# A packed triangular inverse in an encoder block: fill behind its products, level masks on VectorE, row factors by direction

## The chip, the cores and the metric

The kernel runs on the 8 cores of one Trainium2 chip. Each core computes 64 of the 512 tokens of the output, and there is no exchange between cores: every core recomputes what it needs of the whole sequence. The metric is the device time of the slowest core in microseconds (us). The time before is the median of three runs.

## The reference, cut to what matters

The reference is one layer of an encoder (512 tokens, width 1024). What the change touches is its bidirectional gated delta rule: 4 heads of 128, chunks of 64 tokens, one scan per direction. Within a chunk it needs the inverse of a unit triangular matrix:

```python
decay = jnp.exp(jnp.where(tri, g[..., :, None] - g[..., None, :], -jnp.inf))
kb, vb = k * beta[..., None], v * beta[..., None]
a = jnp.where(strict, jnp.einsum('bhncd,bhnjd->bhncj', kb, k) * decay, 0.0)
t_inv = lax.linalg.triangular_solve(eye + a, eye, left_side=True, lower=True, unit_diagonal=True)
u = t_inv @ vb
w = t_inv @ (kb * jnp.exp(g)[..., None])
```

Around it stand a projection of the normalised input (`q`, `k`, `v`, a gated convolution's three inputs, an output gate, two branch gates), the merge `w_o`, a squared-ReLU MLP (`w_ff1`, `w_ff2`), a gated per-layer input (`w_ple_gate`, `w_ple_proj`) and a final norm. All is float32.

## The kernel before, in words

**Order of the work.** One list, SCHEDULE, is written by `make_schedule` (from line 179). Each engine's program walks through this list and emits its own part of each step, so the list sets the order on every engine. `fill(n)` moves the next n units of projection work from the list `dense` into the schedule; `upto(step)` moves all of it up to a step. A unit is `("kv", i, k)`, one of 8 slices of the k or v projection tile i (6 matmuls of 264 columns), or `("unit", j, k)`, one slice of a projection job j for the core's own 64 tokens (two matmuls of 512 columns side by side), or `("halo", j, r)` for the neighbouring tokens that a convolution needs. Jobs in order: q and c, q's halo, b and x, their halo, z, wa, ga, gd, then (after the scan) wd, pp, wo, f1 (four jobs), f2, pg.

**Stages.** First the input is normalised and the k tiles 0 to 3 are projected, convolved (`kv_conv`) and turned to tokens (`tokens`). In the kv tile 4 stand `decay` (cumulated gates by matmul, then exp on ScalarE) and `coefficients` (the spread of beta over rows and directions, group 0 on VectorE, group 1 on GpSimd, multiplied into the decays). `kk` forms k k^T for both groups, `key_factors` and `make_k` scale it, and `seed` masks level 0. Then comes the packed inverse. Four blocks of two chunks and one extra set (the own chunk in the other direction) times 4 heads are 20 sets, in two groups of 10. Each set is kept as four 32 by 32 blocks, one on each quarter of the partitions, so that a product over a set is four matmuls of 32 by 32 (function `blocks`, matmul at line 785). Levels 0 to 4 are `grow` and, from level 1, `join` (which has two products); then `cross` and `cross2` link the halves. A level's masked blocks are made by `level_masked` (lines 568 and 570), level 0 on VectorE, levels 1 to 5 on GpSimd inside `seed`. VectorE copies the result of a `grow` out of PSUM (L1466), ScalarE those of a `join` (L1145, L1147). A step `(what, g, l)` is followed by `fill(INVERSE_FILL)`, one unit, so that TensorE has work while a product is copied out. A join of both groups is 320 matmul records, a grow of both 160: a float32 matmul leaves two records, a kv unit's matmul one.

After the inverse, `maps`, `links` and `base` build the map of each chunk, and `step` scans through seven chunks with `fill(SCAN_FILL)` between steps. `own_out`, `o_norm` and `o_turn` make the core's own result, whose job wd (`w_dn_out`) starts the last stretch of jobs to the end.

**Queues.** Weights come as 67 slabs of 1 MB in the order of use through slots: five in ring_a, six in ring_b, two in ring_c, one in a_wide. SyncE issues each load when its slot is free, in order (L638). Slots of ring_a are free from the start and, after the k and v weights are split (`split`), again; those of ring_b when the last kv tile is projected (they share memory with the normalised input); ring_c after `links`, a_wide after scan step 4. The lines that matter most:

```python
START_FILL, INVERSE_FILL, MAPS_FILL, SCAN_FILL = 3, 1, 1, 3
...
    upto(("kv_conv", H))
    s += [("key_lengths",), ("scan_columns",), ("decayed_keys",)]
    fill(START_FILL)
    for l in range(GROW):
        for what in ("grow", "join") if l else ("grow",):
            for g in range(GROUPS):
                s.append((what, g, l))
                fill(INVERSE_FILL)
```

`key_lengths` (L1403 to L1406, a square root on ScalarE and four small operations) and `scan_columns` (17 small operations) run on VectorE ahead of the first grow's copy; `decayed_keys` (four operations at L1736) on GpSimd.

Of the kernel before, what the change touches and what calls it, by code (L numbers as in the profile page):

```python
# [15 lines left out]
ALU = mybir.AluOpType  # L16
# [4 lines left out]
P = 128  # L21
# [4 lines left out]
H = 4  # L26
# [147 lines left out]
START_FILL, INVERSE_FILL, MAPS_FILL, SCAN_FILL = 3, 1, 1, 3  # L174
# [4 lines left out]
def make_schedule():  # L179
# [6 lines left out]
              4: {1: [("decay", 0), ("decay", 1), ("coefficients", 0), ("coefficients", 1)]}}  # L186
# [31 lines left out]
    def upto(st):  # L218
        while st in dense:
            s.append(dense.pop(0))  # L220
# [5 lines left out]
    upto(("kv_conv", H))  # L226
    s += [("key_lengths",), ("scan_columns",), ("decayed_keys",)]
    fill(START_FILL)
    for l in range(GROW):
        for what in ("grow", "join") if l else ("grow",):  # L230
            for g in range(GROUPS):
                s.append((what, g, l))
                fill(INVERSE_FILL)
    for what in ("cross", "cross2"):
        for g in range(GROUPS):
            s.append((what, g))
            fill(INVERSE_FILL)
# [66 lines left out]
def encoder_block(nc, x_in, x_own, p_own, stream, cols_in, masks_in, out):  # L304
    with ExitStack() as ctx:
# [27 lines left out]
        k_cols = sb("k_cols", [P, 6, NB * H])  # L333
# [72 lines left out]
        off_c = c_lin[:, A_N:A_N + GROW * Q].rearrange("p (l n) -> p l n", l=GROW)  # L406
        n_c = [by_set(lin[:, i * X_N:(i + 1) * X_N]) for lin in (z_lin, a_lin) for i in range(LEVELS // 2)]
# [154 lines left out]

        def level_masked(eng, l):

            half, m = (slice(0, Q), mask_c[:, :, l, :]) if l < GROW else (slice(Q, C), None)
            m = m[:, 0:NB] if l < GROW else dir_c[:, :, half]
            m_back = mask_c[:, NB, l, :] if l < GROW else inc_c[1][:, half]
            eng.tensor_tensor(n_c[l][:, 0:NB * H].rearrange("p (b h) n -> p b h n", b=NB), a_all[:, :, :, half],
                              m.unsqueeze(2).broadcast_to([P, NB, H, Q]), ALU.mult)
            return eng.tensor_tensor(n_c[l][:, NB * H:], a_all[:, 0, :, half],  # L570
                                     m_back.unsqueeze(1).broadcast_to([P, H, Q]), ALU.mult)
# [38 lines left out]

        def factors(eng, g, link):

            b_of, f_of = (beta[:, g * GB:(g + 1) * GB, d * H:(d + 1) * H] for d in (1, 0))
            eng.tensor_tensor(y[:, g], over(f_of, C), spread_over(inc_c[0]), ALU.mult)
            link(eng.tensor_tensor(ax[:, g], over(b_of, C), spread_over(inc_c[1]), ALU.mult))
            return eng.tensor_tensor(y[:, g], y[:, g], ax[:, g], ALU.add)
# [55 lines left out]
        def _(pe):  # L672
# [78 lines left out]
            def decay(g):  # L751

                pe.wait_ge(gx_s[g], DIRS)
                if g == 0:
                    pe.wait_ge(bac_s, 1)
                else:
                    pe.wait_ge(ecol_s, 1)
                for d in range(DIRS):
                    gates = flat(gate_x[d][:, g])
                    for x in range(2):  # L760
                        for t in range(4):
                            last = mm(bank(g, GH)[quarter(t), :, quarter(x)], strict[d][:, quarter(t)],  # L762
                                      gates[:, :, quarter(x ^ t % 2)], start=d + x == 0, stop=d + x == 2)
                last.then_inc(dsum_s, 1)

            def kk(g):
                pe.wait_ge(dexp_s, g + 1)
                pe.wait_ge(silu_s, H)

                def keys(i, t):  # L770
                    at = (g * GB + i // H) * P + t * Q
                    return k_t[:, i % H, at:at + Q]
# [292 lines left out]
        def _(act):  # L1065
# [206 lines left out]
            def final():  # L1272
# [6 lines left out]
                     "maps": maps, "base": base, "step": state_made, "o_norm": o_norm, "evac": evac, "row_norm": row_norm, "finish": finish, "final": final}  # L1279
# [6 lines left out]
        def _(dve):  # L1286
# [101 lines left out]
            def key_factors():  # L1388

                dve.wait_ge(ksq_s, NB * H)  # L1390
                sq, inv_sq, minus = k_cols[:, 0, :], k_cols[:, 4, :], k_cols[:, 5, :]
# [3 lines left out]
                link(V.tensor_scalar(minus, inv_sq, -1.0, None, ALU.mult))  # L1395
                for d in range(DIRS):
                    V.tensor_tensor(c1[:, :, d, :], beta[:, :, d * H:(d + 1) * H],
                                    inv_sq.rearrange("p (c h) -> p c h", c=NB), ALU.mult)
# [37 lines left out]
            def coefficients(g):  # L1436

                if g == 0:
                    dve.wait_ge(beta_s, 1)
                    dve.wait_ge(dsum_s, g + 1)  # L1440
                    factors(V, g, link).then_inc(coef_s[g], 1)
                dve.wait_ge(coef_s[g], 1)
                dve.wait_ge(dexp_s, g + 1)
                V.tensor_tensor(a_t[:, g], a_t[:, g], y[:, g], ALU.mult).then_inc(kdec_s[g], 1)

            def kk(g):
                dve.wait_ge(kk_s[g], 1)
                dve.wait_ge(kdec_s[g], 1)
                link(V.tensor_tensor(flat(a_t[:, g]), bank(g, GH), flat(a_t[:, g]), ALU.mult))

            def make_k(g):

                minus = k_cols[:, 5, :].rearrange("p (b h) -> p b h", b=NB)[:, g * GB:(g + 1) * GB]
                link(V.tensor_tensor(a_t[:, g], a_t[:, g], over(minus, C), ALU.mult))

            def seed():
# [4 lines left out]
                V.tensor_tensor(xt_c, n_c[0], ident32[:].unsqueeze(1).broadcast_to([P, SH, Q]), ALU.add).then_inc(seed_s, 1)  # L1461

# [203 lines left out]
            def final():  # L1666
# [5 lines left out]
                for i in range(2):  # L1672
# [6 lines left out]
                     "coefficients": coefficients, "kk": kk, "make_k": make_k,  # L1679
                     "seed": seed, "grow": grow, "cross": cross, "cross2": cross2, "maps": maps,  # L1680
# [8 lines left out]
        def _(pool):  # L1689
# [34 lines left out]
            def seed():  # L1724

                pool.wait_ge(seed_s, 2)
                pool.wait_ge(maskc_s, 1)
                for l in range(1, LEVELS):
                    level_masked(G, l).then_inc(n_s, 1)

            def decayed_keys():

                pool.wait_ge(scol_s, 1)
                pool.wait_ge(kcopy_s, H)
                for b in range(NB):
                    G.tensor_tensor(k_run[:, b], k_tok[:, b], over(run[:, 2, b, :], P), ALU.mult).then_inc(krun_s, 1)  # L1736

# [6 lines left out]

            def coefficients(g):
                if g == 1:
                    pool.wait_ge(beta_s, 1)
                    pool.wait_ge(dsum_s, g + 1)
                    factors(G, g, link).then_inc(coef_s[g], 1)
# [17 lines left out]
            def halo_make():  # L1767
# [10 lines left out]
            parts = {"squares": squares, "split": split, "compact_masks": compact_masks, "seed": seed, "decayed_keys": decayed_keys,  # L1778
                     "coefficients": coefficients, "spread": spread, "halo_make": halo_make, "finish": finish}
# [132 lines left out]
```

## Time and profile before

| what | value |
|---|---|
| median of the three runs | 389.61 us (385.82 to 390.23) |
| the profiled execution | 383.68 us |
| its span on the slowest core (core 3) | 381.9 us |
| spans of the other cores | 371.5 to 380.7 us |
| busy: TensorE, VectorE, ScalarE, GpSimd | 301.3, 116.1, 99.3, 49.0 us |
| DMA | 74.93 MB, mean 196 GB/s |
| granted TensorE clock, mean | 0.907 |

The span runs from the first to the last instruction of the slowest core; the profiled execution's own time has 1.8 us around it. A busy time is the union of an engine's instructions, and the time of a matmul is modelled at its end, so short matmuls on different quarters overlap. The span cut into 40 equal slices, by the page's row for DMA, shows loads at the start, hardly any between 30% and 43% of the span, and a stream near its full rate from 45% to 92%. A line such as L785 is that of a helper, so its rows hold many steps.

### The profile page before, as it was taken

What the parts mean: (1) busy time and instruction counts of PE and PEld (TensorE: products, weight loads), DVE (VectorE), ACT (ScalarE), POOL (GpSimd) and SP (SyncE); (2) the same over time, 40 slices, a digit from 0 to 9 for tenths busy, and PEclk for the clock granted to TensorE, in tenths of its full rate; (3) what the DMA queues carried; (4) which work ended last, traced back from release to release, by engine and by line L of the source; (5) the groups of instructions that cost most, each with busy time, mean ns of one, the idle gap of its engine ahead of it and who ended that gap; (6) DMA issues with size and microseconds to landing.
All of it is one profiled execution on the core that took longest, in us unless ns stands there. A gap on an engine that the chain in (4) does not pass through costs nothing.

```text
span 381.9 us, 9618 instructions; the slowest of 8 cores (371.5 to 381.9 us)
## 1 busy us (share of the span) xinstructions
PE 301.3 (79%) x4398; PEld 191.6 (50%) x4398; DVE 116.1 (30%) x243; ACT 99.3 (26%) x206; POOL 49.0 (13%) x49
## 2 busy tenths in 40 slices
PE   0779989771858758777999899998889999575863
PEld 0769887660747647642546475553334333121233
DVE  1843576667222121132332721221111000000114
ACT  4722587243041020200232111152121120000132
POOL 0750242637300000010000040000000000000000
PEclk9976996986796898868999999999999999999985
DMA  7996130120003000049975395999999999999800
GB/s 198 314 328 149 71 113 0 25 92 0 6 3 113 5 3 5 3 152 320 347 308 199 148 358 172 320 319 333 326 354 343 343 348 348 348 319 335 352 2 27
DMA packets 15577, 74.93 MB, mean 196 GB/s; under 512 B 3632, under 2 KB 6320, under 8 KB 7088
## 3 DMA queue, kind: packets, MB, share of 16 engines
q1 hardware_dynamic: 15536, 74.31, 57.4%
q8 instruction: 35, 0.57, 0.6%
q14 instruction: 6, 0.05, 0.0%
HBM read 74.04 MB, written 0.26 MB: 195 GB/s over the span
## 4 chain that ended last, share of the span: by engine, by line
PE 63%; DVE 12%; DMA 11%; issue 8%; ACT 4%; SPq 1%; DVEq 0%; ACTq 0%
PE dense L996 24%; DMA ring_b<-stream 9%; PE extra L785 8%; PE dense L708 5%; PE dense L709 3%; PE dense L710 3%; DMA xn<-x_in 2%; PE dense L1036 2%; DVE n_lo L1307 2%; PE extra L887 2%; PE extra L854 2%; PE extra L897 2%; PE extra L827 1%; PE extra L762 1%; PE extra L721 1%
## 5 line engine op out<-in xcount | busy, mean ns | idle before, releaser
L708 PE MATMUL dense<-n_hi,kv_hi 128*128 128x264 f32 x128 | 45.9, 359 | 15.9 <-DVE kv_lo L522 12.9
L709 PE MATMUL dense<-n_lo,kv_hi 128*128 128x264 f32 x128 | 41.4, 323 | 0.1
L710 PE MATMUL dense<-n_hi,kv_lo 128*128 128x264 f32 x128 | 41.1, 321 | 0.0
L708 PEld LDWEIGHTS dense<-n_hi,kv_hi 128*128 128x128 f32 x128 | 28.7, 224 | 18.2 <-DVE kv_lo L522 13.1
L785 PE MATMUL extra<-ring_c 32*32 32x32 f32 x1440 | 18.7, 207 | 14.4 <-issue 14.4
L996 PE MATMUL dense<-ring_b,k_t 128*64 128x512 f32 x80 | 28.9, 596 | 1.0 <-issue 1.0
L709 PEld LDWEIGHTS dense<-n_lo,kv_hi 128*128 128x128 f32 x128 | 29.1, 227 | 0.5 <-issue 0.4
L710 PEld LDWEIGHTS dense<-n_hi,kv_lo 128*128 128x128 f32 x128 | 29.0, 227 | 0.0
L996 PE MATMUL dense<-ring_a,k_t 128*64 128x512 f32 x72 | 25.0, 595 | 2.0 <-ACT conv_t L1208 1.0
L996 PE MATMUL dense<-ring_b,k_tok 128*64 128x512 f32 x56 | 21.6, 596 | 4.9 <-DMA ring_b<-stream 4.9
L785 PEld LDWEIGHTS extra<-ring_c 32*32 32x32 f32 x1440 | 16.6, 119 | 17.1 <-issue 15.9
L1208 ACT ACTIVATE conv_t<-dense 128x512 f32<-128x512 f32 x12 | 7.2, 599 | 68.1 <-PE dense L996 63.7
L996 PE MATMUL dense<-ring_b,n_own 128*64 128x512 f32 x64 | 22.5, 609 | 0.0
L996 PE MATMUL dense<-ring_a,n_own 128*64 128x512 f32 x72 | 21.9, 675 | 0.0
L996 PE MATMUL dense<-ring_a,k_tok 128*64 128x512 f32 x48 | 19.2, 600 | 2.3 <-DMA ring_a<-stream 2.3
L1641 DVE TENSOR_TENSOR h_t<-h_t,dense 128x256 f32<-128x256 f32 x4 | 1.7, 417 | 48.6 <-PE dense L1036 48.6
L996 PEld LDWEIGHTS dense<-ring_a,k_t 128*64 128x64 f32 x72 | 7.6, 137 | 14.0 <-issue 12.8
L785 PE MATMUL extra<-ring_c,z_wide 32*32 32x32 f32 x320 | 4.7, 213 | 12.2 <-DVE ring_c L1466 8.8
L1036 PEld LDWEIGHTS dense<-masks,conv_t 128*128 128x128 f32 x56 | 6.2, 146 | 15.2 <-issue 6.5
L996 PEld LDWEIGHTS dense<-ring_b,k_tok 128*64 128x64 f32 x56 | 6.3, 137 | 15.0 <-issue 8.3
L1145 ACT ACTIVATE ring_c<-extra 128x320 f32<-128x320 f32 x8 | 3.5, 438 | 39.2 <-PE extra L785 39.2
L1036 PE MATMUL dense<-masks,conv_t 128*128 128x128 f32 x56 | 9.6, 297 | 5.0 <-ACT conv_t L1205 2.9
(309 smaller groups left out, 518.6 us busy)
## 6 DMA issues: line engine op xcount, KB each, us to landing
ring_a<-stream SPq DMA_DIRECT2D x28, 1024.0 KB, 14.1
ring_b<-stream SPq DMA_DIRECT2D x28, 1024.0 KB, 14.3
ring_c<-stream SPq DMA_DIRECT2D x7, 1024.0 KB, 13.2
a_wide<-stream SPq DMA_DIRECT2D x3, 1024.0 KB, 17.1
xn<-x_in SPq DMA_DIRECT2D x4, 528.0 KB, 9.1
ring_a<-stream SPq DMA_DIRECT2D x2, 512.0 KB, 9.3
masks<-masks_in SPq DMA_DIRECT2D x1, 800.0 KB, 12.6
h_t<-x_own SPq DMA_DIRECT2D x1, 256.0 KB, 12.4
```

The lines of the kernel that those rows point to most:

```text
L708: mm(o, kv_hi[:, i % 2, w], n_hi[:, k, t], start=first_k, stop=False)
L709: mm(o, kv_hi[:, i % 2, w], n_lo[:, k, t], start=False, stop=False)
L710: last = mm(o, kv_lo[:, i % 2, w], n_hi[:, k, t], start=False, stop=last_k)
L721: last = mm(extra[half(e), 0, b * 16:(b + 1) * 16], xn[:, k, at:at + C], cols[:, C_W16 + k * 16:C_W16 + (k + 1) * 16], start=k + b == 0, s ...
L785: last = mm(compact_bank(at)[quarter(t ^ out_of), i - g * GS, :], lhs(i, quarter(t)), rhs(i, quarter(t)), start=True, stop=True)
L854: last = mm(at_head(at, half(e))(h), lhs[half(e), b * H + h, :], rhs[half(e), b, h, :], start=True, stop=True)
L887: last = mm(step_bank(n, h), k_tok[half(e), b, h, :], v_tok[half(e), b, h, :], start=h % 2 == 0, stop=n == 0 and h % 2 == 1)
L897: last = mm(step_bank(n, h), step_map[n][:, h, :], states[(n - 1) % 2][:, h, :], start=False, stop=h % 2 == 1)
L996: last = mm(dense[half(e), j % 2, :], x, weights(*at), start=first_k, stop=last_k)
L1036: last = nc.tensor.transpose(turned(j)[:, i * P:(i + 1) * P], src, ident)
L1208: A(tok_sb[:, j % 2, :], dense[:, j % 2, :], ACT.Copy).then_inc(evac_s, 1)
L1307: V.scalar_tensor_tensor(n_lo[:, k, :], xn[:, k, :], gain(k), n_hi[:, k, :].bitcast(F32), ALU.mult, ALU.subtract).then_inc(nlo_s, 1)
```

## The change

- The own set's dead half is left out: for the sets of the extra direction only two of the four quarter products are formed (`blocks`).
- `kk` and `decay` read both halves of the moving operand in one matmul, with the second half first on the odd quarters (`own_half_first`), instead of one matmul for each half.
- The spread of beta (`coefficients`, `factors`) goes. `key_factors` makes negative row factors by direction instead (`minus_c1`), `make_k` multiplies by these, and writes the own set apart (`a_own`).
- Levels 1 to 5 are masked on VectorE, each as a step of its own behind the grow of the level before. `decayed_keys` moves from GpSimd to ScalarE, behind the join of level 2. `key_lengths` and `scan_columns` move behind the first grow.
- Two units of fill stand behind every product of the inverse, four at its start, two in a scan step.

```diff
-START_FILL, INVERSE_FILL, MAPS_FILL, SCAN_FILL = 3, 1, 1, 3
+START_FILL, INVERSE_FILL, MAPS_FILL, SCAN_FILL = 4, 2, 1, 2
...
-              4: {1: [("decay", 0), ("decay", 1), ("coefficients", 0), ("coefficients", 1)]}}
+              4: {1: [("decay", 0), ("decay", 1)]}}
...
     s += [("key_factors",), ("make_k", 0), ("make_k", 1), ("seed",)]
-    upto(("kv_conv", H))
-    s += [("key_lengths",), ("scan_columns",), ("decayed_keys",)]
     fill(START_FILL)
     for l in range(GROW):
         for what in ("grow", "join") if l else ("grow",):
             for g in range(GROUPS):
                 s.append((what, g, l))
                 fill(INVERSE_FILL)
+                if l == 0 and g == 0:
+                    s += [("key_lengths",), ("scan_columns",)]
+            if what == "grow":
+                s.append(("level", l + 1))
+        if l == 2:
+            s.append(("decayed_keys",))
...
+        def own_half_first(m, h):
+            halves = m.rearrange("p i (x n) -> p i x n", x=2)
+            return halves[:, :, ::-1] if h else halves
...
-                    for x in range(2):
-                        for t in range(4):
-                            last = mm(bank(g, GH)[quarter(t), :, quarter(x)], strict[d][:, quarter(t)],
-                                      gates[:, :, quarter(x ^ t % 2)], start=d + x == 0, stop=d + x == 2)
+                    for t in range(4):
+                        last = mm(bank(g, GH)[quarter(t)].rearrange("p i (x n) -> p i x n", x=2), strict[d][:, quarter(t)],
+                                  own_half_first(gates, t % 2), start=d == 0, stop=d == 1)
...
-                    for x in range(2):
-                        for t in range(4):
-                            last = mm(bank(g, GH)[quarter(t), i, quarter(x)], keys(i, t), keys(i, t ^ x), start=True,
-                                      stop=True)
+                    for t in range(4):
+                        keys = k_t[:, i % H:i % H + 1, (g * GB + i // H) * P + t // 2 * C:][:, :, 0:C]
+                        last = mm(bank(g, GH)[quarter(t), i:i + 1].rearrange("p i (x n) -> p i x n", x=2),
+                                  keys[:, 0, quarter(t % 2)], own_half_first(keys, t % 2), start=True, stop=True)
...
-                    for t in range(4):
+                    for t in range(4) if i < NB * H else (2, 3):
                         last = mm(compact_bank(at)[quarter(t ^ out_of), i - g * GS, :], lhs(i, quarter(t)),
                                   rhs(i, quarter(t)), start=True, stop=True)
...
+            def decayed_keys():
+                act.wait_ge(scol_s, 1)
+                act.wait_ge(kcopy_s, H)
+                act.wait_ge(dsum_s, GROUPS)
+                for b in range(NB):
+                    for h in range(H):
+                        last = A(k_run[:, b, h, :], k_tok[:, b, h, :], ACT.Copy, scale=run[:, 2, b, h:h + 1])
+                    last.then_inc(krun_s, 1)
...
+                for d in range(DIRS):
+                    last = V.tensor_tensor(minus_c1[:, d], c1[:, :, d, :], over(small_cols(C_ROW + d * NB, NB), H), ALU.mult)
+                link(last)
+                link(V.scalar_tensor_tensor(minus_c1[:, DIRS], minus_c1[:, 0], -1.0, minus_c1[:, 1], ALU.mult,
+                                            ALU.subtract))
+                link(V.tensor_scalar(minus_c1[:, 0, 0, :], c1[:, 0, 1, :], -1.0, None, ALU.mult))
...
-                link(V.tensor_tensor(a_t[:, g], a_t[:, g], over(minus, C), ALU.mult))
+                if g == 0:
+                    link(V.tensor_tensor(a_own, a_t[:, 0, 0], over(minus_c1[:, 0, 0, :], C), ALU.mult))
+                link(V.tensor_tensor(a_t[:, g], a_t[:, g], over(minus_c1[:, DIRS, g * GB:(g + 1) * GB, :], C), ALU.mult))
...
+            def level(l):
+                level_masked(V, l).then_inc(n_s, 1)
```

## Rows read from the trace of the kernel before

**Rows 1.** Stretches: length; busy PE, PEld, DVE, ACT, POOL; granted clock, DMA share, GB/s
```profile
95.85:169.60 73.75, 52.59 (x2366) 45.65 (x2366) 14.05 (x25) 13.54 (x26) 4.35 (x9) 0.82 0.09 29
169.60:187.30 17.70, 15.70 (x74) 5.39 (x72) 4.51 (x7) 3.21 (x6) 0.00 (x0) 0.86 1.00 317
187.30:222.90 35.60, 33.66 (x318) 20.52 (x318) 16.73 (x46) 8.60 (x27) 0.53 (x1) 1.00 0.66 253
222.90:251.80 28.90, 28.90 (x167) 16.27 (x168) 6.31 (x11) 5.57 (x12) 4.05 (x6) 1.00 0.80 272
251.80:264.90 13.10, 11.79 (x74) 6.59 (x72) 3.27 (x10) 5.31 (x15) 0.00 (x0) 1.00 0.99 331
264.90:316.30 51.40, 48.30 (x254) 18.98 (x254) 6.07 (x16) 9.27 (x15) 0.00 (x0) 1.00 1.00 343
316.30:356.40 40.10, 29.61 (x121) 8.94 (x120) 0.69 (x1) 0.60 (x1) 0.00 (x0) 1.00 0.99 339
```

**Rows 2.** Chain that ended last, late part: start us, us, what
```profile
282.14 7.06 PE dense L996 x32
...
352.73 3.66 PE dense L996 x14
```

**Rows 3.** The same chain, in the inverse
```profile
109.22 1.61 issue
...
122.80 0.48 issue
...
165.89 1.84 issue
```

**Rows 4.** Three short stretches, columns as in Rows 1
```profile
106.88:109.22 2.34, 2.32 (x127) 2.02 (x127) 0.25 (x1) 1.75 (x4) 0.00 (x0) 1.00 0.02 7
...
67.64:71.48 3.84, 3.84 (x34) 3.69 (x30) 1.94 (x2) 1.55 (x2) 3.50 (x3) 1.00 0.00 0
122.00:126.00 4.00, 3.52 (x149) 3.29 (x138) 0.00 (x0) 0.88 (x2) 0.00 (x0) 0.50 0.01 4
```

**Rows 5.** The page: busy by engine, a DMA queue (packets, MB), a load's time to landing
```profile
PE 301.3 (79%) x4398; PEld 191.6 (50%) x4398; DVE 116.1 (30%) x243; ACT 99.3 (26%) x206; POOL 49.0 (13%) x49
...
q8 instruction: 35, 0.57, 0.6%
...
ring_a<-stream SPq DMA_DIRECT2D x28, 1024.0 KB, 14.1
```

**Rows 6.** SyncE in order of time: start us, us, what, count
```profile
165.14 4.90 SPq L638 DMA_DIRECT2D ring_b<-stream  x6
```

**Rows 7.** Groups by line and shape: count, busy us, mean ns, idle before
```profile
L1115 ACT ACTIVATE junk<-k_tok 128x128 f32<-128x128 f32 x16 | 4.8, 299 | 0.1
...
L762 PE MATMUL extra<-yx,masks 128*32 128x256 f32 x64 | 5.0, 480 | 0.0
...
L777 PE MATMUL extra<-k_t 128*32 128x32 f32 x256 | 2.8, 198 | 2.0 <-issue 2.0
```

**Rows 8.** In order of time, from key_factors to level 1
```profile
78.90 0.18 DVE L1392 TENSOR_SCALAR k_cols<-k_sq 128x16 f32<-128x16 f32 x1 [1.83 <-ACT junk L1115]
...
81.23 0.69 DVE L568 TENSOR_TENSOR z_wide<-ring_c 128x512 f32<-128x512 f32 x1
81.84 0.28 DVE L570 TENSOR_TENSOR z_wide<-ring_c 128x128 f32<-128x128 f32 x1
...
85.34 1.64 DVE L1339 SCALAR_TENSOR_TENSOR conv_t<-sq_x,cols,conv_t 128x512 f32<-128x512 f32 x1
...
94.08 1.23 DVE L522 TENSOR_TENSOR kv_lo<-ring_a,kv_hi 128x1024 fp32r<-128x1024 f32 x1
...
95.85 1.29 PE L785 MATMUL extra<-ring_c,z_wide 32*32 32x32 f32 x80 [8.81 <-DVE ring_c L1466]
```

**Rows 9.** In order of time, from the own norm to w_dn
```profile
257.58 0.42 DVE L1576 TENSOR_TENSOR own_x<-o_t,masks 64x256 f32<-64x256 f32 x1
...
264.36 0.48 DVE L1581 SCALAR_TENSOR_TENSOR w_end<-extra,cols,z_silu 128x256 f32<-128x256 f32 x1 [4.96 <-PE extra L827]
```

More of the change, by code:

```diff
@@ L332, in encoder_block @@
         c1 = sb("c1", [P, NB, DIRS, H])
-        k_cols = sb("k_cols", [P, 6, NB * H])
+        k_cols = sb("k_cols", [P, 5, NB * H])
+        minus_c1 = sb("minus_c1", [P, DIRS + 1, NB, H])
         k_sq = sb("k_sq", [P, NB * H])
@@ L406, in encoder_block @@
         off_c = c_lin[:, A_N:A_N + GROW * Q].rearrange("p (l n) -> p l n", l=GROW)
+        a_own = c_lin[:, C_SPARE + SETS * GROW * Q:C_SPARE + SETS * GROW * Q + HC].rearrange("p (h n) -> p h n", h=H)
         n_c = [by_set(lin[:, i * X_N:(i + 1) * X_N]) for lin in (z_lin, a_lin) for i in range(LEVELS // 2)]
@@ L569, in level_masked @@
                               m.unsqueeze(2).broadcast_to([P, NB, H, Q]), ALU.mult)
-            return eng.tensor_tensor(n_c[l][:, NB * H:], a_all[:, 0, :, half],
+            return eng.tensor_tensor(n_c[l][:, NB * H:], a_own[:, :, half],
                                      m_back.unsqueeze(1).broadcast_to([P, H, Q]), ALU.mult)
@@ L609, in tiles @@
             return a[:, i * H:(i + 1) * H, :]
[L611 to L616, printed above, removed]
         block = ctx.enter_context(nc.Block())
@@ L768, in kk @@
                 pe.wait_ge(silu_s, H)
-                def keys(i, t):
-                    at = (g * GB + i // H) * P + t * Q
-                    return k_t[:, i % H, at:at + Q]
                 for i in range(GH):
-                    for x in range(2):
-                        for t in range(4):
-                            last = mm(bank(g, GH)[quarter(t), i, quarter(x)], keys(i, t), keys(i, t ^ x), start=True,
-                                      stop=True)
+                    for t in range(4):
+                        keys = k_t[:, i % H:i % H + 1, (g * GB + i // H) * P + t // 2 * C:][:, :, 0:C]
+                        last = mm(bank(g, GH)[quarter(t), i:i + 1].rearrange("p i (x n) -> p i x n", x=2),
+                                  keys[:, 0, quarter(t % 2)], own_half_first(keys, t % 2), start=True, stop=True)
                 last.then_inc(kk_s[g], 1)
@@ L1278, in _ @@
                      "gate_sums": gate_sums, "key_lengths": key_lengths, "decay": decay, "join": join, "cross": cross,
-                     "maps": maps, "base": base, "step": state_made, "o_norm": o_norm, "evac": evac, "row_norm": row_norm, "finish": finish, "final": final}
+                     "decayed_keys": decayed_keys, "maps": maps, "base": base, "step": state_made, "o_norm": o_norm, "evac": evac, "row_norm": row_norm, "finish": finish, "final": final}
             for what, *at in SCHEDULE:
@@ L1390, in key_factors @@
                 dve.wait_ge(ksq_s, NB * H)
-                sq, inv_sq, minus = k_cols[:, 0, :], k_cols[:, 4, :], k_cols[:, 5, :]
+                sq, inv_sq = k_cols[:, 0, :], k_cols[:, 4, :]
                 V.tensor_scalar(sq, k_sq[:], EPS, None, ALU.add).then_inc(ksum_s, 1)
@@ L1394, in key_factors @@
                 link(V.reciprocal(inv_sq, sq))
-                link(V.tensor_scalar(minus, inv_sq, -1.0, None, ALU.mult))
                 for d in range(DIRS):
-                    V.tensor_tensor(c1[:, :, d, :], beta[:, :, d * H:(d + 1) * H],
-                                    inv_sq.rearrange("p (c h) -> p c h", c=NB), ALU.mult)
+                    last = V.tensor_tensor(c1[:, :, d, :], beta[:, :, d * H:(d + 1) * H],
+                                           inv_sq.rearrange("p (c h) -> p c h", c=NB), ALU.mult)
+                link(last)
+                for d in range(DIRS):
+                    last = V.tensor_tensor(minus_c1[:, d], c1[:, :, d, :], over(small_cols(C_ROW + d * NB, NB), H), ALU.mult)
+                link(last)
+                link(V.scalar_tensor_tensor(minus_c1[:, DIRS], minus_c1[:, 0], -1.0, minus_c1[:, 1], ALU.mult,
+                                            ALU.subtract))
+                link(V.tensor_scalar(minus_c1[:, 0, 0, :], c1[:, 0, 1, :], -1.0, None, ALU.mult))
             def key_lengths():
@@ L1434, in spread @@
                                 .broadcast_to([P, GB, H, C]), ALU.mult).then_inc(gx_s[g], 1)
[L1436 to L1444, printed above, removed]
             def kk(g):
                 dve.wait_ge(kk_s[g], 1)
-                dve.wait_ge(kdec_s[g], 1)
+                dve.wait_ge(dexp_s, g + 1)
                 link(V.tensor_tensor(flat(a_t[:, g]), bank(g, GH), flat(a_t[:, g]), ALU.mult))
             def make_k(g):
-                minus = k_cols[:, 5, :].rearrange("p (b h) -> p b h", b=NB)[:, g * GB:(g + 1) * GB]
-                link(V.tensor_tensor(a_t[:, g], a_t[:, g], over(minus, C), ALU.mult))
+                if g == 0:
+                    link(V.tensor_tensor(a_own, a_t[:, 0, 0], over(minus_c1[:, 0, 0, :], C), ALU.mult))
+                link(V.tensor_tensor(a_t[:, g], a_t[:, g], over(minus_c1[:, DIRS, g * GB:(g + 1) * GB, :], C), ALU.mult))
             def seed():
@@ L1678, in _ @@
                      "key_factors": key_factors, "key_lengths": key_lengths, "scan_columns": scan_columns, "spread": spread,
-                     "coefficients": coefficients, "kk": kk, "make_k": make_k,
-                     "seed": seed, "grow": grow, "cross": cross, "cross2": cross2, "maps": maps,
+                     "kk": kk, "make_k": make_k,
+                     "seed": seed, "level": level, "grow": grow, "cross": cross, "cross2": cross2, "maps": maps,
                      "links": links, "base": base, "step": state_made, "own_qk": own_qk_, "rows": rows, "own_q": own_q_,
@@ L1722, in compact_masks @@
                     .then_inc(maskc_s, 1)
[L1724 to L1736, printed above, removed]
             def spread(g):
@@ L1743, in spread @@
                                 .broadcast_to([P, GB, H, C]), ALU.mult).then_inc(gx_s[g], 1)
[L1745 to L1749, printed above, removed]
             def finish(t):
@@ L1776, in halo_make @@
                 G.tensor_tensor(halo_sel[:, 2:4], halo_sum[:], halves[1][:, 0:2], ALU.mult).then_inc(halo_s, 1)
-            parts = {"squares": squares, "split": split, "compact_masks": compact_masks, "seed": seed, "decayed_keys": decayed_keys,
-                     "coefficients": coefficients, "spread": spread, "halo_make": halo_make, "finish": finish}
+            parts = {"squares": squares, "split": split, "compact_masks": compact_masks,
+                     "spread": spread, "halo_make": halo_make, "finish": finish}
             for what, *at in SCHEDULE:
```

## The prediction, made before the result was known

> **What bounds the kernel now.** I first cut the span into stages with the table of busy time by stretch [rows 1]. The packed inverse, from grow of level 1 to cross2, fills 95.85 to 169.60 us: TensorE is busy 52.59 of 73.75 us and DMA moves 29 GB/s. From 169.6 to 264.9 TensorE has little idle time, and the weight stream runs at 253 to 331 GB/s. From 264.9 on the stream is saturated (343 GB/s), and from 316.3 to 356.4 TensorE waits for it: 40.10 − 29.61 = 10.5 us idle. The last slab of f2 lets TensorE go on at 352.73 [rows 2], 29.2 us before the end of the span of 381.9.
>
> Next, what stops TensorE inside the inverse. The chain of waits [rows 3] has pauses put down to "issue", in the middle of a product, where no semaphore stands. Between the pause that ends at 106.90 and the next, at 109.22, lie 127 matmuls [rows 4]. The page counts 4398 matmuls, as many weight loads, and 35 instruction packets [rows 5]: 8796 / 35 = 251 records, some 126 matmuls, for a packet. So TensorE runs through a packet in 2.3 us and then waits for the next one. Over the inverse, 2366 matmuls take 73.75 us, 31.2 ns each, or 3.9 us for 127. The pause shrinks where the packet's own work is slow: it is 0.48 us at 122.80, with a granted clock of 0.50 [rows 3, 4]. I read this as a fetch of some 3.9 us that runs beside the execution of a packet: work of few instructions is free until its packet takes 3.9 us.
>
> The Trainium skill, Runtime: NRT & Kernel Launch, section Instruction fetch mechanics, says that the next page of 256 instructions is fetched while the current one runs, and that this is hidden. The size agrees with the 127 matmuls; hidden it is not here. What its rule would make of the time is rival 2.
>
> Last, the stream. The six slots of ring_b are issued at 165.14 [rows 6], when the last kv unit is done. Of 67 slabs 9 are loaded before this, and 58 wait for it.
>
> **The change, part by part.**
>
> *Fill.* Five kv units (6 matmuls each) take 3.84 us, 0.77 us each [rows 4]; eight dense units take 7.06 us, 0.88 us each [rows 2]; I use 0.9. Before, the 22 steps of the inverse hide 21 kv units and one dense unit; 11 more (q/c, its halo, two of b/x) run bare from 169.6 to 187.3, beside the chain of kv_conv 7. After, the 22 steps take 44 units, 21 kv and 23 dense, and the last kv unit stands behind the 11th step instead of the 21st. START_FILL moves nothing: its fourth unit is the one that stood ahead of key_lengths.
>
> *Own-set halves, kk, decay.* A product over both groups falls from 160 to 144 matmul records, kk from 256 to 128, decay from 64 to 32, the last two with twice the columns. A record of kk costs 2.8 / 256 = 11 ns; by columns, decay's 256 take 5.0 / 64 = 78 ns, so 64 would take 20 ns [rows 7]. That decay ran partly at the low clock, so I take 11 ns, and kk saves 1.4 us; at 20 ns it saves nothing. The moving operand that starts with its second half stands in no row: nothing below, and above the same 1.4 us.
>
> *Start of the inverse.* Before, key_factors begins at 78.90, level 0 ends at 82.1, and TensorE starts level 1 at 95.85 after 8.81 us of waiting [rows 8]. After, kk is 1.4 us shorter and the 2.0 us pause inside it [rows 7] falls behind it, since 160 fewer records lie ahead (−3.1 with tokens 3); four small operations of 0.2 us and a_own, half of a 0.7 us row, come in front (+1.3). Level 0 ends at 80.3. Then VectorE's queue: xt_c 0.8, kv_conv 4 with its wait for ScalarE 3.0 (the 1.64 us piece ran beside GpSimd's level work, which is gone), ScalarE's SiLU and kv_hi 1.8, kv_lo 1.2, a copy 0.5, key_lengths 1.0, scan_columns 2.2, a copy 0.5, level 1 of 0.69 + 0.28 [rows 8]. The sum is 12.0: level 1 starts at 92.4, −3.4. Bounds: 0, if the pause stays in kk and the new order costs what it saves, and −6.
>
> *Levels on VectorE*: five of 0.97 us, each behind a grow's copies. VectorE is busy 14.05 of 73.75 us there, cover enough; without it each costs 1 us, 5 in all. *decayed_keys on ScalarE*: 16 pieces of 0.30 us [rows 7], 4.8 us ahead of kv_conv 7's tap and the next join. TensorE then meets tokens 7 some 2 us early, though a fetch runs meanwhile: 0 to 2, I take 1.
>
> *Length of the inverse.* From level 1 on there are 14 products × 144 = 2016 records, 17 kv units × 6 = 102, dense units and halos 114, tokens and turns 28: 2260. To the end of level 2 it is 970 at 31.2 ns, 30.3 us. The kv tiles end at 92.4 + 30.3 + 1.7 = 124.4, 40 us earlier. The other 1290 take 40.2 us by instructions; by work, 1152 × 11.5 ns + 23 × 0.9 + 4 = 38. Grow pairs are bound by work, joins by instructions; the larger of the two, pair by pair, sums to 42. End: 92.4 + 30.3 + 42 + 1 = 166. The inverse stays as long as it was, with 22 more units in it.
>
> *From maps to w_dn.* Maps start at 166 instead of 187.3, −21.3. Up to own_out 31 units become 25, of other kinds: b/x, halo and z units (6 × 0.9 + 4 × 1.0 + 0.5) and 1.6 of turns leave, five gd units and a turn (5.2) come: −6.3. With three units a step TensorE is never idle from 222.9 to 251.8 (28.90 of 28.90 us [rows 1]); I take it that two still cover the copies between steps, with 0.5 us for each of six steps, 3 in all, as the upper bound. Behind own_out 7 units become 2; the norm's diagonal stands at 258.0, 6.2 us after own_out's start, and o_turn and yd take 2.1 more [rows 9]: 13.1 becomes 8.3, −4.8. w_dn starts at 232.5, −32.4.
>
> *The tail.* Without waits for weights: 232.5 + 117.0 − 10.5 = 339.0. The stream: at w_dn 20 dense slabs are used and 14 slots full, 34 of 63; loading 29 of them between 124.4 and 234 needs 89 of 110 us. f2's last slab is the 25th of the 29 left: 25 × 1.049 MB at 343 GB/s = 76.5, so 311; + 29.2 = 340. The two bounds meet; with some of both I take 341.
>
> **Sum.** −3.4 (start), −0.2 (inverse), −17.7 (bare units), −6.3, −4.8, and −8.5 of the 10.5 in the tail: −41 on the span. The profiled execution took 383.68 and becomes 342.7. The median of the runs shown, 389.61, is 1.5% above it; scaled, 348.
>
> **Rivals.**
>
> 1. *Fill does not hide the pauses*: a packet costs its work plus 1.5 us. Then the first half takes 7.6 × (2.8 + 1.5) = 33, the second 38 + 10 × 1.5 = 53, the inverse is 14 us longer, w_dn starts at 246 and the span is 355: 362 scaled. For it: pauses of 1.61 and 1.84 us in packets of different make [rows 3]. Against it: the 0.48 at the low clock.
>
> 2. *Fill covers them wholly.* Then the inverse lasts its TensorE work, 22 + 38 = 60 us, w_dn starts near 220, and the stream alone sets the end: 222 + 76.5 + 29.2 = 328, scaled 335. Against it: a pause every 127 matmuls. The skill's sentence that fetches are hidden would make this of it.
>
> 3. *Slower: instruction packets queue behind the stream*, which now runs beside the second half, 10 packets; before, the inverse had 29 GB/s beside it. To lose 41 us each must take 8.0 us instead of 3.9; from there on the change loses. At the 14.1 us that a slab takes from issue to landing [rows 5] it would be 141 instead of 42, and the run some 58 us longer, near 448. Against it: the pause at 165.89, with six loads just issued, is 1.84 us [rows 3, 6]; and from 187.3 to 222.9, under 253 GB/s, TensorE is busy 33.66 of 35.60 us, though with 318 matmuls only. The skill, DMA: Bandwidth & Descriptors, section Queues, rings and completion order, has each DMA engine take turns between queues packet by packet; by that a fetch waits for a packet and not for the queue.
>
> 4. *Within 2%*: rival 3 at 7.2 to 8.8 us a packet gives −8 to +8.
>
> **How the numbers follow.** Forecast 0.70, rival 1 0.15, rival 2 0.06, rival 3 0.05, rival 4 0.04. Two per cent, 8 us, is about what a measurement here tells from no change. Faster by more: 0.91; within: 0.04; slower: 0.05. The forecast's own bounds (start 0 to −6, uncovered levels, copies and tokens 0 to 9, runs that spread from 386 to 390) give 341 to 358; rival 1 reaches 362. Range 339 to 363, with most of rival 1 in it.
>
> **What would show it.** Right: ring_b's six loads issued near 125 us, not 165; no bare q/c units between cross2 and maps; an inverse from level 1 of still about 73 us, TensorE some 90% busy in its second half; w_dn near 232; a few us of waiting for weights in f2. Wrong: pauses as many and as long in the second half (rival 1), or of 4 us and more under the stream (rival 3); TensorE held there by a level, a join's copy or kv_conv, that is by VectorE's or ScalarE's queue.

## The result, and the profile after

The changed kernel takes 376.4 us (median of 4 runs, 376.0 to 376.95) against 388.4 for the kernel before on the same chip: 0.970 of it, 95% interval 0.963 to 0.976. A later timing on another chip gave 0.971 (0.966 to 0.977). Some runs of every kernel fall into a slower state of the chip, so here and below a time is the median of all runs, a ratio with its interval is taken from the other runs alone, and the two need not agree exactly. The forecast was 348, with a range of 339 to 363: the sign was right, and 28 us of the 41 did not come.

Stretches of the changed kernel, with the columns of [rows 1]: the first and the second half of the inverse (cut where the last kv unit ends), maps to base, the steps up to 247.0 us, what follows up to w_dn (own_out, with its first matmul at 248.6, and the norm), and from w_dn to f2's last slab in two pieces.

```profile
89.65:127.60 37.95, 31.99 (x1056) 29.35 (x1056) 10.72 (x18) 13.11 (x30) 0.00 (x0) 0.78 0.09 31
127.60:188.70 61.10, 46.30 (x1209) 21.61 (x1210) 12.68 (x26) 10.43 (x22) 1.01 (x5) 0.86 0.62 209
188.70:223.30 34.60, 33.07 (x299) 21.16 (x298) 15.61 (x41) 7.90 (x26) 4.08 (x6) 1.00 0.44 151
223.30:247.00 23.70, 23.70 (x143) 14.24 (x144) 6.74 (x12) 5.05 (x10) 0.00 (x0) 1.00 0.98 332
247.00:257.10 10.10, 8.85 (x60) 5.70 (x56) 2.84 (x10) 5.52 (x15) 0.00 (x0) 1.00 0.93 324
...
257.10:275.00 17.90, 16.09 (x68) 6.05 (x68) 1.61 (x4) 2.39 (x4) 0.00 (x0) 0.90 0.79 271
275.00:345.60 70.60, 61.37 (x293) 21.67 (x292) 5.15 (x13) 7.46 (x12) 0.00 (x0) 0.98 1.00 335
```

Level 1 starts 6.2 us earlier than in [rows 1] and the bare units are gone, but maps start at 188.7, where they started at 187.3. The second half of the inverse takes 61.1 us for 1209 matmuls, and it now has 209 GB/s beside it. The chain of waits shows what stops TensorE there (start us, us, what):

```profile
134.24 2.93 issue
137.17 0.96 PE extra L784 x63
138.13 1.73 PE dense L995 x4
139.87 1.87 PE dense L1011 x8
141.73 0.37 PE extra L784 x28
142.10 2.30 issue
144.40 1.59 PE extra L784 x93
146.00 3.14 PE dense L995 x8
149.13 0.30 PE extra L784 x19
149.43 2.46 issue
...
156.75 0.94 issue
...
161.04 3.59 issue
164.63 0.64 PE extra L784 x43
```

The pauses are of the kind of [rows 3], in the middle of a product, but longer. They end at 137.17, 144.40, 151.89, 157.69 and 164.63: a packet every 6.9 us, where the kernel before had one every 3.9. In the timeline, from each of the first four to the next pause lie 127 or 128 matmuls, one instruction packet, and from the last 254, two (the chain leaves out matmuls that run beside it). The clock falls too. The eight matmuls of L995 at 146.00 take 3.14 us, at a mean clock of 0.60; later, at 1.00, eight of the same take 1.87:

```profile
179.84 1.87 PE dense L995 x8
```

The stream runs because SyncE issues its loads as soon as the kv units end:

```profile
127.66 4.53 SPq L642 DMA_DIRECT2D ring_b<-stream  x6
139.90 2.22 SPq L642 DMA_DIRECT2D ring_a<-stream  x2
```

### The profile page after: what moved, and what is told of

Same layout as the page of the kernel before. It is cut to its first block, busy times and chain, and to the rows that moved or that the text cites. A ratio compares the mean times of both kernels' runs of the same rounds, so it can differ in the third digit from the quotient of the medians.

```text
span 374.2 us, 8822 instructions; the slowest of 8 cores (364.6 to 374.2 us)
## 1 busy us (share of the span) xinstructions
PE 304.2 (81%) x3998; PEld 187.8 (50%) x3998; DVE 112.4 (30%) x252; ACT 104.9 (28%) x223; POOL 30.5 (8%) x32
## 4 chain that ended last, share of the span: by engine, by line
PE 66%; DMA 11%; DVE 11%; issue 7%; ACT 4%; SPq 0%; DVEq 0%; ACTq 0%
PE dense L995 27%; DMA a_wide<-stream 9%; PE extra L784 7%; PE dense L712 4%; PE dense L714 3%; PE dense L713 3%; DMA xn<-x_in 2%; PE dense L1035 2%; DVE n_lo L1316 2%; PE extra L886 2%; PE extra L853 2%; PE dense L1011 2%; PE extra L896 2%; PE extra L826 1%; PE extra L765 1%
## 5 line engine op out<-in xcount | busy, mean ns | idle before, releaser
L784 PE MATMUL extra<-ring_c 32*32 32x32 f32 x1296 | 16.6, 198 | 14.5 <-issue 14.5
L995 PE MATMUL dense<-ring_b,k_t 128*64 128x512 f32 x88 | 26.2, 596 | 1.0 <-issue 1.0
L995 PE MATMUL dense<-ring_b,n_own 128*64 128x512 f32 x72 | 26.5, 631 | 0.0
L995 PE MATMUL dense<-ring_a,n_own 128*64 128x512 f32 x72 | 25.3, 733 | 0.0
L995 PE MATMUL dense<-ring_a,k_t 128*64 128x512 f32 x80 | 21.6, 596 | 2.0 <-ACT conv_t L1217 1.0
L995 PE MATMUL dense<-ring_b,k_tok 128*64 128x512 f32 x56 | 18.1, 595 | 2.2 <-DMA ring_b<-stream 2.2
L1476 DVE TENSOR_TENSOR ring_c<-extra,ident 128x320 f32<-128x320 f32 x10 | 4.9, 489 | 44.9 <-PE extra L784 44.9
L995 PE MATMUL dense<-ring_a,k_tok 128*64 128x512 f32 x40 | 14.4, 694 | 4.0 <-DMA ring_a<-stream 4.0
L995 PEld LDWEIGHTS dense<-ring_a,k_t 128*64 128x64 f32 x80 | 6.6, 137 | 13.9 <-issue 12.6
L1100 ACT ACTIVATE conv_t<-sq_x,cols 128x512 f32<-128x512 f32 x8 | 5.8, 722 | 26.7 <-DVE sq_x L1344 26.7
L995 PEld LDWEIGHTS dense<-ring_b,k_t 128*64 128x64 f32 x88 | 8.8, 137 | 8.5 <-issue 7.6
```

What stands on the lines that cost most here:

```text
L995: last = mm(dense[half(e), j % 2, :], x, weights(*at), start=first_k, stop=last_k)
```

## The experiments

**Theory A**: the weight stream, brought forward under the products by the doubled fill, delays TensorE's instruction packets, and what it moves early is lost again because no slot is free for more. **Rival B**: units and products mixed slow TensorE by themselves. **Rival C**: the fill is worth its bare units wherever the stream is. **Rival D**: the levels on VectorE or the decayed keys on ScalarE hold the products.

**Which part of the change brings the 12 us.** First the change without its fill, then the fill without the rest.

```diff
 (in the changed kernel)
-START_FILL, INVERSE_FILL, MAPS_FILL, SCAN_FILL = 4, 2, 1, 2
+START_FILL, INVERSE_FILL, MAPS_FILL, SCAN_FILL = 4, 1, 1, 3
 (in the kernel before)
-START_FILL, INVERSE_FILL, MAPS_FILL, SCAN_FILL = 3, 1, 1, 3
+START_FILL, INVERSE_FILL, MAPS_FILL, SCAN_FILL = 4, 2, 1, 2
```

> The changed kernel with one unit of fill behind a product step (START, INVERSE, MAPS, SCAN fill 4, 1, 1, 3); all else of the change stays. Theory A (the weight stream beside the inverse delays TensorE's instruction packets from 3.9 to about 7 us, so the doubled fill buys back only what it costs): the k and v units end some 30 us later, the stream stays out of most of the inverse, no packet there takes over 4.5 us, and the time is that of the changed kernel within 2%, 369 to 384 us. Rival C (the second unit of fill is worth its own time, some 15 us of the 17.7 us of bare units, beside the stream or not): 388 us or more. Rival D (something else of the change holds the inverse): a second half of the inverse over 55 us although no stream runs beside it.

> The kernel before with the fill constants of the change alone (4, 2, 1, 2 for 3, 1, 1, 3); packing, row factors, levels and moving operands as before. Theory A: packets at 3.9 us in the first half, about 7 us beside the stream; the fill alone is worth 0 to 6 us, 382 to 389 us, and the rest of the 12 us that the change brings comes from its other parts (as the run with one unit of fill, 375.7, says). Rival C: the doubled fill is what brought the 12 us, 377 us or less.

With a single unit: 375.7 us against 384.6 (0.982, 0.968 to 0.996). The fill alone: 389.1 against 390.8 (1.005, 0.991 to 1.019). So the fill by itself is worth nothing that shows, and C falls. The change without it keeps the larger part of the gain, and its interval reaches that of the whole change. The single-fill kernel starts maps at 174.4, 14 us ahead of the changed one, and ends level with it. The stretches from 127.6 to 160, 230 and 250 us show how, the changed kernel first, then the single fill:

```profile
127.60:160.00 32.40, 23.17 (x567) 10.03 (x570) 6.48 (x12) 4.30 (x8) 1.01 (x5) 0.84 0.85 276
160.00:230.00 70.00, 62.90 (x987) 36.71 (x987) 22.98 (x56) 15.01 (x42) 4.08 (x6) 0.95 0.46 164
230.00:250.00 20.00, 20.00 (x122) 11.95 (x122) 5.82 (x10) 5.78 (x10) 0.00 (x0) 1.00 0.97 318
```
```profile
127.60:160.00 32.40, 24.61 (x923) 20.44 (x924) 9.34 (x17) 6.10 (x13) 1.00 (x5) 0.86 0.13 42
160.00:230.00 70.00, 66.32 (x501) 36.42 (x502) 24.30 (x59) 15.36 (x41) 4.57 (x6) 0.99 0.79 269
230.00:250.00 20.00, 19.28 (x115) 10.12 (x114) 4.38 (x12) 6.65 (x17) 0.00 (x0) 1.00 0.98 331
```

Length times GB/s, from 127.6 us on: by 160 us the changed kernel has moved 8.9 MB and the other 1.4. Then it has no free slot while the inverse drags on (its next five ring_b loads are issued from 178.43 us on, the two of ring_c at 217.85), the stream drops to 164 GB/s, and by 250 us both have moved 26.8 MB. The lead of 7.6 MB is gone.

**Is it the stream?** In both of these runs the b and x units read slabs of q and c and leave out their own, so that the second can do without the stream until the inverse is over.

```diff
+STAND_IN = {("b", 0): ("q", 0), ("x", 0): ("c", 0)}
...
 (second run only, in load)
                 if by == "kv":
                     sp.wait_ge(kv_s, KV_TILES)
+                    sp.wait_ge(trix_s, GROUPS)
```

> The changed kernel, with the b and x projections reading the weight slabs of q and c, so that four of the ring_b slabs and the rest of those panels are never loaded (59 slabs of 67); this is the base for the next run. The stream still starts when the k and v units end. Theory A: the second half of the inverse stays at 58 to 63 us with pauses of 2.3 to 3.6 us at the packets, as in the changed kernel (61.1 us); the end comes 5 to 15 us earlier for the slabs saved. Rival B (the mix of units and products slows TensorE by itself): the same.

> The run before this one (b and x read the slabs of q and c), and SyncE holds the ring_b loads until the inverse is over, so that no stream runs beside its second half. Theory A: packets at 3.9 us there, pauses of 1 to 1.8 us, the second half of the inverse 40 to 46 us instead of about 61, maps about 17 us earlier. Rival B (the mix of units and products slows TensorE, stream or not): second half 57 us or more. Rival D (the levels on VectorE or the decayed keys on ScalarE hold the products): the same 57 us, with the waits of TensorE ended by VectorE or ScalarE. Between them, 47 to 56 us: the stream has a part of it only.

From the end of the kv units to maps, without and with the hold:

```profile
128.30:179.90 51.60, 41.56 (x1209) 19.67 (x1208) 12.65 (x26) 10.33 (x22) 1.01 (x5) 0.93 0.46 166
```
```profile
125.20:164.70 39.50, 37.61 (x1206) 18.25 (x1206) 12.60 (x26) 10.31 (x22) 1.00 (x5) 1.00 0.02 4
```

The first ran below its expectation of 58 to 63 us: five ring_a loads come late there (168.80), so the stream beside it is thinner, 166 GB/s. Held back, the same work takes 39.5 us, the pauses fall to 1.0 us in all, and the granted clock is 1.00 (2.4 GHz) throughout. B and D fall: units, products, levels and decayed keys are all still there. Of the 21.6 us that the changed kernel loses against this, 12.9 are more idle time (14.80 against 1.89) and 8.7 are slower work (46.30 against 37.61 us busy): its mean clock is 0.86, with pieces at 0.50 (1.2 GHz) between the pauses. One such piece, 3 us behind the pause of 3.59 us, has no stream beside it:

```profile
168.00:170.00 2.00, 2.00 (x9) 1.58 (x11) 0.56 (x2) 0.57 (x2) 0.00 (x0) 0.50 0.00 0
```

**The stream alone, in the kernel before.** Its own inverse, with 36 MB loaded into a buffer that nobody reads any more.

```diff
+            for n in range(BESIDE):            # 36, behind the seed
+                h = n % DEEP                   # 2, then 1
+                if n >= DEEP:
+                    sp.wait_ge(beside_s[h], 16 * (n // DEEP))
+                sp.dma_start(xn_lin[:, h * SLAB:(h + 1) * SLAB], stream[KV_SLABS + n]).then_inc(beside_s[h], 16)
```

> The kernel before, unchanged but for 36 loads of 1 MB of the stream into a buffer that is no longer read, two in flight at a time, from the first product of the inverse on; the loads that the kernel itself needs next wait for them, so its end tells nothing and the stretch of the inverse is the measure. Theory A: packets go from 3.9 to about 7 us, the inverse from 73.7 us to 105 to 130. Rival B or D (the change's own work slows it): the inverse stays at 73 to 78 us. Rival E (only loads with six or more in flight delay the packets, two leave them room): packets under 5 us, the inverse 75 to 90 us.

> The kernel before with the same 36 loads of 1 MB beside its inverse as in the run with two in flight, but one in flight at a time. There TensorE's packets came every 6.6 us at 305 to 316 GB/s, and the inverse took 138 us instead of 73.7. Theory A1 (a packet waits for what lies queued ahead of it on the DMA engines): with half as much queued the packets come every 4.8 to 5.6 us. Theory A2 (a packet waits for one transfer of the stream, whatever is queued): still 6.2 us or more while a load is on its way.

> The kernel before with the same 36 MB beside its inverse in 144 loads of a quarter of a slab's columns (2 KB rows instead of 8 KB), eight in flight, so 2 MB on the way as with two whole slabs. Theory A1 (what lies queued ahead, in bytes): as with two whole slabs, a packet every 6.6 us. Theory A2 (a packet waits for single rows of the stream, as engines take turns between queues): the wait for a packet shrinks with the row from 3.3 us to about 1 us more than without a stream, a packet every 4.4 to 5.2 us. Should the stream slow down with the smaller rows, the rate is read beside it.

> The kernel before with the same 36 MB beside its inverse in 144 loads of 32 partitions of a slab (8 KB rows as in the kernel), eight in flight. Theory A1 (bytes queued ahead): a packet every 6.6 us, as with two whole slabs. Theory A3 (a packet waits for the one load that is being worked on): 256 KB instead of 1 MB, so a packet every 4.5 to 5.2 us.

The same 60 us of each: two slabs in flight, one in flight, quarters by columns, quarters by partitions.

```profile
100.00:160.00 60.00, 31.97 (x1138) 28.33 (x1138) 5.91 (x9) 7.41 (x13) 0.00 (x0) 0.61 0.94 308
```
```profile
100.00:160.00 60.00, 38.22 (x1442) 33.89 (x1442) 9.09 (x14) 9.95 (x18) 0.00 (x0) 0.63 0.60 202
```
```profile
100.00:160.00 60.00, 32.14 (x1090) 28.46 (x1091) 6.12 (x10) 7.48 (x14) 0.00 (x0) 0.59 0.97 278
```
```profile
100.00:160.00 60.00, 22.91 (x776) 20.32 (x780) 5.42 (x8) 6.09 (x10) 0.00 (x0) 0.55 1.03 222
```

In all four traces 127 or 128 matmuls lie between two pauses. At 127 a packet, 60 us hold 9.0, 11.4, 8.6 and 6.1 packets: one every 6.7, 5.3, 7.0 and 9.8 us. The kernel before has 2024 matmuls in this stretch, one packet every 3.8 us. So the stream alone does it, against B and D once more and against E, since two in flight are enough. With two in flight it is 120.4 us from level 1 to the last product, instead of 72.6; the 138 us that a text above names for this is not what the trace gives.

One in flight fits A1. Both theories that the wait shrinks with the row (A2) or with the load (A3) fall: rows a quarter as long leave it at 7.0, and loads of 32 partitions make it worse, at fewer GB/s. But A1 does not hold either: the last run has the same 2 MB in flight and 9.8 us instead of the 6.6 expected, and the changed kernel, which issues six loads at once and two more by 142.1 us, has no more than 6.9. What sets the wait is open. For whole slabs the price goes by bytes: (6.7 − 3.8) us for 2.06 MB a packet and (5.3 − 3.8) for 1.07 are both 1.4 us a MB. The quarters come dearer, 1.6 and 2.8 us a MB. The price has the slower clock in it: 3.6 us of work a packet with two in flight, 2.7 in the kernel before.

**What sets the tail.**

```diff
+                part = slice(0, SLAB // 2 if LOADS.index(s) >= HALF_FROM else SLAB)     # 36
-                sp.dma_start(slab(s), stream[s]).then_inc(slab_s[SLOT[s]], 16)
+                sp.dma_start(slab(s)[:, part], stream[s][:, part]).then_inc(slab_s[SLOT[s]], 16)
```

> The changed kernel, but of the last 31 slabs of the stream only the first half of the columns is loaded (the units that read the other half read what stood there before). It asks what the stretch from 250 us on is bound by. In the changed kernel 32.8 MB were left to land at 250 us, in the kernel with a single unit of fill 32.8, in the kernel before 36.6, and they end at 374, 371 and 382 us. Theory T1 (the stream sets the tail, and all that the change brought in the tail is its 3.8 MB): all waits for slabs from 257 us on vanish and the end comes 10 to 16 us earlier, at 358 to 364 us of span. Theory T2 (TensorE's own work sets the tail, as 49.98 of 53.10 us busy at 257 to 310 us suggests): under 6 us earlier.

The span falls from 374.2 to 361.9, although maps and own_out's first matmul come within a microsecond of where they were (187.8 and 247.7, against 188.6 and 248.6). From there to the end it is 114.2 us against 125.6. The changed kernel waits 7.9 us for slabs in this stretch and this run not at all; the other 3.5 us are TensorE's work (102.03 us busy against 98.50). T1 holds: the stream costs the tail 11 us, by one profile of each.

**Taking the bytes away in the whole kernel.** Three slabs (8, 7 and 9), which the fill reads, go through at once. The others wait until slab 8 has been read, or until the last product, or only from slab 15 on.

```diff
+                if s == HELD:                                      # 12; 12; 15
+                    sp.wait_ge(used_s, SLAB_END[8][1] + 1)         # second run: sp.wait_ge(trix_s, GROUPS)
                 sp.dma_start(slab(s), stream[s]).then_inc(slab_s[SLOT[s]], 16)
```

> The whole changed kernel, all 67 slabs, but SyncE lets only the three slabs that the fill itself needs land when the k and v units end, and holds the others until slab 8 has been read, near the inverse's end. Theory A (packets wait for the stream; what the stream moved early is lost again, as its slots are full from 160 us on): second half of the inverse 38 to 46 us instead of 61.1, maps at 167 to 175 us instead of 188.7, as many MB left at 250 us as now or fewer, the time 358 to 368 us against 376.4. Rival F (the stream sets the end from its own start, so holding it back costs what it saves): maps as early, but more MB left at 250 us than 32.8, the time 374 us or more.

> The same with the other slabs held until the last product step is over. Theory A: inverse as in the run before or 1 to 3 us shorter, but unit 12's slab is then awaited for 4 to 8 us at the maps; the time within 5 us of the run before, rather later. Rival F: later by the whole shift of the stream, about 10 us.

> The changed kernel as it is, beside the next two on the same chip, as the run that held seven of its slabs back was timed on another chip with a wide interval (364.3 us, ratio 0.908 to 0.967). Both theories: about 0.97 of the kernel before.

> The changed kernel with three slabs let through when the k and v units end, and the rest held until slab 8 has been read. Theory A: 0.93 to 0.95 of the kernel before, 8 to 16 us below the changed kernel of the same chip. Rival (the first timing was the chip's or the spread's doing): within 4 us of it.

> The same with slabs 12, 13 and 14 let through as well, so 6 MB land beside the products instead of 3 (10 in the changed kernel). With theory A in doses of 1.2 to 1.3 us of TensorE a MB, as the loads of one and of two in flight beside the products of the kernel before gave: the inverse's second half 3 to 5 us longer than with 3 MB, the time between the two others, 2 to 5 us above the run with 3 MB. Rival (the dose does not matter, only whether the stream runs on to the end): as the run with 3 MB within 1 us.

| Kernel (last three on one chip) | us | ratio to before, interval | kv end to maps, us | GB/s there |
|---|---|---|---|---|
| held until slab 8 is read | 364.3 | 0.937 (0.908 to 0.967) | 49.5 | 141 |
| held to maps | 370.7 | 0.948 (0.918 to 0.978) | 52.0 | 104 |
| changed | 374.1 | 0.971 (0.966 to 0.977) | 60.2 | 212 |
| slabs 12 to 14 let through too | 367.5 | 0.955 (0.949 to 0.961) | 54.0 | 174 |
| held until slab 8 is read | 364.5 | 0.940 (0.933 to 0.947) | 50.9 | 140 |

The stretch in the last three, in that order:

```profile
131.40:191.60 60.20, 46.91 (x1207) 22.51 (x1206) 12.57 (x26) 10.42 (x22) 1.00 (x5) 0.82 0.64 212
```
```profile
127.60:181.60 54.00, 42.97 (x1209) 19.66 (x1208) 12.64 (x26) 10.30 (x22) 1.01 (x5) 0.91 0.52 174
```
```profile
124.40:175.30 50.90, 40.99 (x1209) 19.23 (x1208) 12.80 (x26) 10.31 (x22) 1.00 (x5) 0.94 0.44 140
```

The time follows the bytes. Over 39.5 us without a stream, 20.7 us for 12.8 MB, 14.5 for 9.4 and 11.4 for 7.1: 1.5 to 1.6 us a MB. So the dose matters, and the intervals of the ratios with 3 and with 6 MB do not overlap. Rival F falls, since holding the stream back costs less than it saves. Held to the maps, TensorE waits 7.0 us there for slab 12; the kernel's time is 6.4 us longer than with the first hold, where up to 5 was expected, but the two intervals overlap widely, so this cost does not stand clear of the noise. One size was missed: with the first hold, kv end to maps takes 49.5 us, not 38 to 46. The version that lets three slabs through beats both kernels: 9.6 us below the changed one on one chip, 6% below the kernel before.

## Why the prediction was wrong, step by step

Against the forecast for the profiled execution (342.7; measured 376.0), maps start 22.7 us late, maps to w_dn take 1.9 us more, and the tail 8.6: 33.2. That the sign was right is in part luck: the largest term, −17.7 for the bare units, did not come as time, as the fill alone gives 1.005 and the rest of the change 0.982.

- **Start of the inverse**: forecast 92.4, measured 89.65, 2.8 us better. The changed kernel on the other chip has 93.4, so the term is within its scatter.
- **First half**: forecast 32 us, measured 37.95. This term was mis-sized, stream or not: held, it is 38.3. I took 31.2 ns a record from a stretch with one kv unit behind a product [rows 1]. With two, TensorE's work alone is the 32 us (31.99 busy, clock 0.78), and 6 us of pauses put down to "issue" come on top.
- **ring_b's loads near 125 us**: right, 127.66. No bare units before maps: right.
- **Second half, "the larger of the two, pair by pair, sums to 42"**: the step that failed. From the end of the kv units to maps the forecast has 41.6 us (124.4 to 166); it measured 61.1, some 19 us longer. Without the stream the stretch is 39.5. What failed is the 3.9 us a packet, carried from a stretch with 29 GB/s beside it into one with 209. That was rival 3's mechanism at a size below rival 4's 7.2 to 8.8 us: 6.9 us a packet while the stream runs, with shorter pauses again later (0.81 us at 175.70, 1.17 at 185.03). The work term failed with it: 38 us forecast, 37.61 measured without the stream, 46.30 with it, at a clock of 0.86. I gave rivals 3 and 4 a chance of 0.09 together.
- **The evidence against rival 3** could not bear its weight. The pause at 165.89 [rows 3] began 0.8 us after SyncE started on the six loads, which took it 4.9 us to issue [rows 6]: the stream had hardly begun. And from 187.3 to 222.9 there are 318 matmuls in 35.6 us, 2.5 packets with 14 us for each to arrive: a packet of 7 us would not show there. A row tells of a mechanism only where the mechanism would have cost time.
- **Turns between queues.** By the Trainium skill, DMA: Bandwidth & Descriptors, section Queues, rings and completion order, a DMA engine takes turns between queues and changes over after a whole DMA packet. From this the prediction worked out that a fetch waits for a packet and not for the queue. Here smaller rows and smaller loads did not shorten the wait (7.0 and 9.8 us against 6.7), so the measurement decides: the rule did not bound it.
- **Rival 2's rule.** By the Trainium skill, Runtime: NRT & Kernel Launch, section Instruction fetch mechanics, the next page's fetch runs behind the current one and is mostly hidden. Of the second half without a stream the trace agrees: 1.0 us of pauses in 39.5, at 4.0 us of work a packet, so that there the stretch is near rival 2's 38. Of the inverse before it does not [rows 3], nor of the second half beside the stream: 14.2 us of pauses in 61.1.
- **Rival 1** (work plus 1.5 us a packet) would have its pauses without the stream too; they are not there.
- **Maps to w_dn**: forecast 66.5 us, measured 68.4. Two units a step do cover the steps (23.70 of 23.70 us busy up to 247.0).
- **Tail, −8.5**: it did not come; w_dn to the end takes 117.1 us, as before (117.0). Its count was off: 25 slabs at 343 GB/s, 76.5 us, from w_dn to f2's last slab. The two stretches from 257.1 to 345.6 hold 17.9 × 271 + 70.6 × 335, 28.5 MB or 27.2 slabs, and 88.5 us. Some 7 us are the two slabs, 4 the 271 GB/s of the first stretch, the rest the 335. I took the early start of the stream as lead that stays; it was lost by 250 us. That the stream is what binds there was right: with its last 31 slabs halved the tail is 11 us shorter.

## What to carry to other kernels

Where TensorE runs short instructions that come in packets, a large transfer beside it has a price per byte (here 1.4 to 1.7 us a MB in loads of 1 MB, with the slower clock), so work that frees a stream early should be costed with the stream beside the products. Let through only what those products need, and hold the rest until they are nearly over. Bytes landed early count only while slots come free: compare the MB moved at a later mark, not the start of the stream.

## What the runs showed of the hardware

- An instruction packet of TensorE, 127 or 128 of these matmuls, comes every 3.8 us without a stream, every 5.3 us at 202 GB/s, 6.7 at 308, and 9.8 at 222 GB/s in loads of 32 partitions. The size of the rows hardly matters: 6.7 with rows of 8 KB, 7.0 with 2 KB.
- A second loss comes with the pauses. With the same matmuls the granted clock is 1.00 without them and 0.82 to 0.86 with them, and the work takes 46 to 47 us instead of 37.6. That the pauses are what lowers the clock is argued from the order in the trace (the clock is at 0.50 behind a pause with no stream beside it, 168 to 170 us); no run changed the clock alone.
